# Dot product and diagonal of a step side by side on VectorE, and the second routing unit moved forward

## The diff under test

In the loop over steps VectorE now does the dot product and the diagonal of the same step next to each other; step 0 keeps its dot product ahead of the loop. The second unit is routed behind 9 steps where it was 12. Its queries stand on TensorE right behind step 3 and the transposes of the other tokens' x, its scores behind step 7. The queries and scores of units 2 and 3 are placed behind later steps, and ScalarE's order and the order of the PSUM banks follow. No work is added or removed.

```diff
@@ -85,7 +85,7 @@
 
 
 
-ROUTE_AFTER = (12, 8, 8)
+ROUTE_AFTER = (9, 8, 8)
 HALF_K = TOPK // 2
 
 
@@ -108,9 +108,10 @@
                  (("out", 0), "dve"), (("x1T", 0, 0), "act"), (("x1T", 0, 1), "dve"),
                  (("q", 0), "act"), (("qT", 0), "act"), (("out", 1), "dve_late"), (("sc", 0), "dve"),
                  *[(("x1", 0, r), "act") for r in range(QUARTERS)], (("x1T", 1, 0), "act"), (("x1T", 1, 1), "act"),
+                 (("q", 1), "act"), (("qT", 1), "act"), (("sc", 1), "dve"),
                  (("q", 2), "act"), *[(("x1", 1, r), "act") for r in range(QUARTERS)], (("ln2",), "act"),
-                 (("q", 1), "act"), (("qT", 1), "act"), (("sc", 1), "dve"),
-                 (("q", 3), "act"), (("qT", 2), "act"), (("sc", 2), "dve"), (("qT", 3), "act"), (("sc", 3), "dve"),
+                 (("qT", 2), "act"), (("sc", 2), "dve"),
+                 (("q", 3), "act"), (("qT", 3), "act"), (("sc", 3), "dve"),
                  (("y", 0), None), (("y", 1), None)])
     return jobs
 
@@ -731,40 +732,40 @@
             swap_stats(1, 1, late_pieces_ps)
             step(3)
             transposed_x1(1)
+            queries(1)
+            step(4)
+            step(5)
+            step(6)
+            transposed_queries(1)
+            step(7)
+            key_scores(1)
+            step(8)
             queries(2)
-            step(4)
             whole_rows(1)
             ln2_rows()
-            step(5)
-            step(6)
-            queries(1)
-            step(7)
-            step(8)
             step(9)
-            transposed_queries(1)
             step(10)
-            key_scores(1)
-            for s in range(11, TOPK + 1):
+            step(11)
+            transposed_queries(2)
+            step(12)
+            step(13)
+            key_scores(2)
+            for s in range(14, TOPK + 8):
                 step(s)
             queries(3)
-            step(TOPK + 1)
-            step(TOPK + 2)
-            step(TOPK + 3)
-            transposed_queries(2)
-            step(TOPK + 4)
-            step(TOPK + 5)
-            key_scores(2)
-            step(TOPK + 6)
+            step(TOPK + 8)
+            step(TOPK + 9)
+            step(TOPK + 10)
             transposed_queries(3)
-            step(TOPK + 7)
-            step(TOPK + 8)
+            step(TOPK + 11)
+            step(TOPK + 12)
             key_scores(3)
 
             def keep_warm(n):
                 for _ in range(n):
                     nc.tensor.matmul(warm_ps, ident, ident, start=True, stop=True)
 
-            for s in range(TOPK + 9, STEPS):
+            for s in range(TOPK + 13, STEPS):
                 if s == STEPS // 2:
                     for i in range(2):
                         open_job(("y", i))
@@ -890,28 +891,25 @@
             for j in range(2):
                 transposed_x1(1, j)
             gelus(4, 7)
+            queries(1)
+            transposed_queries(1)
+            gelus(7, ROUTE_AFTER[0])
             queries(2)
-            gelus(7, 8)
             whole_rows(1)
             evac(("ln2",), ln2_sb, bank(("ln2",)).rearrange("p (i n) -> p i n", i=2))
-            gelus(8, 10)
-            queries(1)
-            gelus(10, 11)
-            transposed_queries(1)
-            gelus(11, ROUTE_AFTER[0] + 1)
             gate_exponentials(1)
-            gelus(ROUTE_AFTER[0] + 1, TOPK + 3)
+            gelus(ROUTE_AFTER[0], 12)
+            transposed_queries(2)
+            gelus(12, TOPK + ROUTE_AFTER[1])
+            gate_exponentials(2)
+            gelus(TOPK + ROUTE_AFTER[1], TOPK + 11)
             queries(3)
-            gelus(TOPK + 3, TOPK + 6)
-            transposed_queries(2)
-            gelus(TOPK + 6, TOPK + ROUTE_AFTER[1] + 1)
             transposed_queries(3)
-            gate_exponentials(2)
-            gelus(TOPK + ROUTE_AFTER[1] + 1, NORM_AFTER + 1)
+            gelus(TOPK + 11, NORM_AFTER)
             ln_std(LN_2)
-            gelus(NORM_AFTER + 1, 2 * TOPK + ROUTE_AFTER[2] + 1)
+            gelus(NORM_AFTER, 2 * TOPK + ROUTE_AFTER[2])
             gate_exponentials(3)
-            gelus(2 * TOPK + ROUTE_AFTER[2] + 1, STEPS)
+            gelus(2 * TOPK + ROUTE_AFTER[2], STEPS)
             ln_std(LN_2 + 1)
 
             act.wait_ge(out_ready, 2)
@@ -1217,8 +1215,8 @@
                 u, k = divmod(s, TOPK)
                 if s == STEPS // 2 - 1:
                     evacuated(dve, ("x1", 1, QUARTERS - 1))
-                if s + 1 < STEPS:
-                    dot(s + 1)
+                if s:
+                    dot(s)
                 weigh(s)
                 if s == 2:
                     first_norm_stats(1)
```

## What the kernel has to compute

```python
def peer_ffn(x, w_q, sub_keys, expert_u, expert_v):
    q = (xt @ w_q).reshape(n_tok, PEER_HEADS, 2, D_SUBKEY)
    sc = jnp.einsum('thzd,hznd->thzn', q, sub_keys)
    top_v, top_i = lax.top_k(sc, PEER_TOPK)
    cand_s = top_v[:, :, 0, :, None] + top_v[:, :, 1, None, :]
    cand_i = top_i[:, :, 0, :, None] * N_KEYS + top_i[:, :, 1, None, :]
    ...
    best_s, pos = lax.top_k(cand_s, PEER_TOPK)
    e_idx = jnp.take_along_axis(cand_i, pos, axis=-1)
    gate = jax.nn.softmax(best_s, axis=-1)
    ...
        hidden = jnp.einsum('pd,pkd->pk', xb, expert_u[idx])
        act = jax.nn.gelu(hidden, approximate=False)
        return jnp.einsum('pk,pkd->pd', g * act, expert_v[idx])
```

## Where the time went without the edit

| what | before |
|---|---|
| median of three runs | 301.01 us |
| the profiled execution, its time | 300.92 us |
| span of its slowest core | 298.8 us |
| spans of the eight cores | 294.9 to 298.8 us |
| DVE, PE, POOL, ACT busy | 163.9, 172.3, 82.5, 58.9 us |
| read from HBM by that core | 92.47 MB |
| chain of work that ended last: DMA, PE, DVE | 49%, 29%, 10% |
| of it the transfers of the expert gathers | 46% |

### Its profile

How to read it: one execution, slowest core, us unless ns; L and a number is a source line. 1 busy time by engine, 2 the same in 40 slices (tenths; PEclk the granted TensorE clock), 3 DMA queues, 4 the chain that set the end, 5 groups by cost and what they waited for, 6 DMA issues and landing times.

```text
span 298.8 us, 4893 instructions; the slowest of 8 cores (294.9 to 298.8 us)
## 1 busy us (share of the span) xinstructions
PE 172.3 (58%) x1981; PEld 112.1 (38%) x1981; DVE 163.9 (55%) x479; ACT 58.9 (20%) x159; POOL 82.5 (28%) x92
## 2 busy tenths in 40 slices
PE   8799999999701499321864407353321633423983
PEld 8676548685400245211432205122110311212662
DVE  3680101833395555489743798547479755354362
ACT  2251203740320233112010221013012100000020
POOL 3000301300164215114832304523330743226100
PEclk9999999999955559855585555555555555555559
DMA  6999999999679999999999999999999999999960
GB/s 170 320 347 338 331 368 297 342 332 337 216 249 292 324 331 348 333 343 291 317 336 343 337 333 344 325 344 340 336 329 325 330 336 341 306 340 345 314 212 18
DMA packets 12893, 93.04 MB, mean 311 GB/s; under 512 B 1604, under 2 KB 1860, under 8 KB 3784
## 3 DMA queue, kind: packets, MB, share of 16 engines
q0 software_dynamic: 9520, 67.11, 67.3%
q1 hardware_dynamic: 3272, 25.56, 25.9%
q10 hardware_dynamic: 80, 0.07, 0.1%
HBM read 92.47 MB, written 0.26 MB: 310 GB/s over the span
## 4 chain that ended last, share of the span: by engine, by line
DMA 49%; PE 29%; DVE 10%; issue 7%; POOL 3%; SPq 1%; ACT 1%; DVEq 0%; POOLq 0%
DMA w_place<-in_experts,expert 46%; PE psum L468 6%; PE psum L475 6%; PE psum L711 3%; PE psum L672 3%; DMA w_place<-in_w_in 3%; POOL w_place L1303 3%; PE psum L612 2%; PE psum L522 2%; PE psum L765 2%; PE psum L499 1%; DVE o_place L1178 1%; DVE diag L1188 1%; SPq L372 1%; DVE top_i L1129 1%
## 5 line engine op out<-in xcount | busy, mean ns | idle before, releaser
L711 PE MATMUL psum<-w_place,diag 128*32 128x128 f32 x1024 | 63.6, 396 | 117.2 <-DVE diag L1188 117.2
L1303 POOL DMA_INDIRECT w_place<-in_experts,expert x67 | 73.5, 1097 | 148.7 <-PE psum L711 100.2
L711 PEld LDWEIGHTS psum<-w_place,diag 128*32 128x32 f32 x1024 | 36.3, 150 | 142.7 <-DVE diag L1188 140.0
L1178 DVE SCALAR_TENSOR_TENSOR o_place<-w_place,o_place 128x1024 f32<-128x1024 f32 x32 | 39.3, 1227 | 38.5 <-DMA w_place<-in_experts,expert 38.5
L1178 DVE SCALAR_TENSOR_TENSOR o_place<-w_place,x 128x1024 f32<-128x1024 f32 x32 | 39.2, 1225 | 33.4 <-DMA w_place<-in_experts,expert 33.2
L878 ACT ACTIVATE active<-hidden 128x1 f32<-128x1 f32 x64 | 12.9, 202 | 141.0 <-DVE o_place L1178 141.0
L468 PE MATMUL psum<-w_place,x_place 128*128 128x256 f32 (+1 forms) x80 | 20.2, 406 | 2.1 <-DMA w_place<-in_w_in 1.4
L1188 DVE TENSOR_SCALAR diag<-same_token,active,gate 128x32 f32<-128x32 f32 x64 | 19.1, 298 | 0.9 <-ACT active L878 0.8
L475 PE MATMUL psum<-x_place,w_place 128*128 128x128 f32 (+2 forms) x80 | 18.0, 382 | 0.0
L468 PEld LDWEIGHTS psum<-w_place,x_place 128*128 128x128 f32 x80 | 14.8, 190 | 6.8 <-DMA w_place<-in_w_in 2.3
L475 PEld LDWEIGHTS psum<-x_place,w_place 128*128 128x128 f32 x80 | 11.4, 191 | 5.9 <-issue 3.9
(11 more groups left out here) (174 smaller groups left out, 193.4 us busy)
## 6 DMA issues: line engine op xcount, KB each, us to landing
q_place<-in_wq SPq DMA_DIRECT2D x4, 2048.0 KB, 18.9
o_place<-in_w_out SPq DMA_DIRECT2D x1, 4096.0 KB, 44.4
w_place<-in_w_in SPq DMA_DIRECT2D x1, 3072.0 KB, 21.2
w_place<-in_w_in SPq DMA_DIRECT2D x2, 1536.0 KB, 29.8
q_place<-in_x_rolled SPq DMA_DIRECT2D x3, 512.0 KB, 10.1
w_place<-in_experts,expert POOLq DMA_INDIRECT x67, 17.5
w_place<-in_w_in SPq DMA_DIRECT2D x2, 512.0 KB, 7.7
w_place<-in_w_in SPq DMA_DIRECT2D x1, 1024.0 KB, 12.6
```

What stands on the lines that cost most here:

```text
L711: last = nc.tensor.matmul(y_of[2 * s // STEPS][rows(r), i, :], diag[:, s % DIAGS, :], ring[:, s % RING, at:at + HALF_WIDE], start=False, s ...
L1178: nc.vector.scalar_tensor_tensor(out=products[:, s % 2, :], in0=ring[:, s % RING, 0:D], scalar=1.0, in1=x1_of[2 * s // STEPS], op0=ALU.mul ...
L1303: return nc.gpsimd.indirect_dma_start(out=out, out_offset=None, in_=experts, element_offset=first, in_offset=bass.IndirectOffsetOnAxis(ap= ...
```

## A guess before measuring

The prediction took transfers to bound the expert steps, with gains only at the second unit's hole and behind the last transfer. From 301.0 us it subtracted 1.2 (hole) and 1.3 (end), giving 298.5 us, range 296.8 to 300.3.

## On the chip

New time over old: 0.9946, so faster.

The changed kernel takes 298.56 us, the median of 20 runs (297.68 us the lowest), against 300.35 us for the kernel before in as many. The ratio is 0.9946, with a 95% interval from 0.9932 to 0.9961, so it is 1.6 us faster (0.0054 x 300.35). A few executions fell in a slower state of the chip (309.44 us is one of these 20); ratios leave them out and medians do not, so that a ratio need not be the quotient of the two medians beside it. The profiled execution took 297.89 us. The median of the 20 runs of before lies 0.66 us under the 301.01 us of three runs that stood ahead of the prediction.

A forecast was written before the change was run, and what follows sets the result against it.

The forecast's parts named there:

- The transfers are the limit in the expert steps: Expert steps: a gather takes 3.1 us at 339 GB/s, VectorE's dot product and diagonal for it 1.23 and 0.33 us.
- The hole closes, 1.2 us: Second unit's routing: rates of 270 and 311 GB/s leave 1.4 us of transfers missing; 1.2 us of it is gained.
- Routing three steps sooner closes it: Second unit: routing after 9 steps, some three gathers sooner, closes nearly all of the 1.4 us of missing transfers.
- The end, 1.3 us of 2.5: Last steps: steps 61 and 62 reach TensorE a us or more sooner, gaining 1.3 of 2.5 us behind the last diagonal.
- The price, gelu waits, costs nothing: VectorE waits for the gelu: 1.8 us per dot product and diagonal, below 3.1; costs only some catching-up speed after routings.
- The rival of the prediction, 302.8 us: After a 10 us routing, slots come free 0.5 us per step later, queue thin three times: 302.8 us; chance of slower 0.06.

## Looking back

### Why the prediction was right, and where its terms were off

**The main cause.** The change removed two separate delays of about the same size; the runs do not rank them. One was in the last steps. Each diagonal stood behind the dot product of the next step, so TensorE began its last stretch of work late, and in that stretch stood eight products whose results are not used, which took 3.03 us on the slowest core. With the diagonals moved up in the last six steps alone the kernel took 298.99 us, 0.9965 of before (0.9939 to 0.9991), about 1.0 us. Leaving the order alone and taking out five of those eight products gave 298.36 us, 0.9969 of before (0.9947 to 0.9990). The mean time from the last diagonal to the statistics fell from 2.70 to 1.76 us in the first of them, to 1.31 us in the second, and to 1.55 us in the changed kernel. The other delay was a thinned queue of transfers at the routing of the second unit, on four of the eight cores: 1.1 us of transfer time in the mean, worth 0.5 to 0.7 us of time by the central values of the runs that closed it.

**The transfers are the limit in the expert steps: held.** With the second routing pushed back to 14 steps, and the order changed in the last six, the kernel took 305.08 us, 1.0201 of before. It had 7.6 us of transfer time missing around that routing where the same kernel with 12 steps had 1.5, took 6.7 us longer, and ended its last diagonal 5.1 us later in the mean of the cores. Time in which the queue is thin is paid for at the end for the most part. By the Trainium skill, "DMA: Bandwidth & Descriptors", section "Anatomy of one DMA — SWDGE (gpsimd) path", the DMA engines themselves wait for no semaphore, and the waiting is done by the sequencer that issues; the trace agrees in that GpSimd waited 19.07 us for the experts there while the engines' share fell to 0.04.

**The hole closes, 1.2 us: the mechanism held, the size was read from one core.** The prediction took the missing transfers from the rates of core 6, 270 and 311 GB/s in two stretches of 5 us. Over 130 to 145 us the cores of the kernel before ran at 289, 330, 330, 301, 292, 336, 307 and 334 GB/s, so that 1.1 us was missing in the mean and almost nothing on four of them. With the old order (the dot product of step s+1 ahead of the diagonal of step s) and only the new routing place the kernel took 0.9982 of before (0.9957 to 1.0008), a central value of 0.5 us that is not told from none. Added to a kernel that had the new order in its last six steps already, the new routing place brought 0.9965 of before down to 0.9940, 0.7 us, with intervals that overlap. The central values so put the hole at 0.5 to 0.7 us and the traces at 1.1 us of transfer time; the foretold 1.2 us is above all of them, but the timings do not exclude it.

**Routing three steps sooner closes it: true, but not needed.** With only the order changed and the routing left behind 12 steps, the rate in this stretch was 336 to 345 GB/s on every core, and the kernel took 298.32 us, 0.9959 of before (0.9933 to 0.9986). The prediction put the closing of the hole to the routing place and took the reordering for worth nothing until the last steps. Each of the two closes the hole by itself: routing three steps sooner alone brought the rate to 329 to 343 GB/s, and the new order alone starts the routing some 3 us sooner, since the dot product of step 12 and the wait for its gather no longer stand in front of it. The changed kernel at 0.9946 (0.9932 to 0.9961) is not told from the one with the new order alone, so the new routing place is not shown to add anything to it. The new places of the queries and scores of the third and fourth unit were never tried by themselves.

**The end, 1.3 us of 2.5: held, somewhat less, and on half of the cores by a wait one step earlier.** In time it is about 1.0 us, in the mean stretch 2.70 - 1.55 = 1.15 us. The prediction said that TensorE came late to the eight unused products because the diagonals of steps 61 and 62 stood behind the dot products of 62 and 63. TensorE in the kernel before, core 6:

```profile
285.80 1.08 PE L711 MATMUL psum<-w_place,diag 128*32 128x128 f32 x16 [1.38 <-DVE diag L1188]
...
288.39 1.08 PE L711 MATMUL psum<-w_place,diag 128*32 128x128 f32 x16
```

The first row is step 60 and the second step 61. The last diagonal TensorE stood waiting for was that of step 60, until 285.80; it stood behind the dot product of step 61. The diagonal of step 61 ended at 287.45, and TensorE took that step up at 288.39, straight behind three unused products at the low clock; from 285.80 to the end it never stood still for a diagonal. Cores 4, 5 and 7 show the same; cores 1, 2 and 3 waited last for the diagonal of step 61, as foretold, and core 0 alone for that of step 62 (0.78 us). So on the slowest core the lateness was that of an earlier diagonal than the prediction named, carried to the end by unused products. In the kernel after, on the same core, step 61 begins at 283.91, 3.55 us ahead of the end of the last diagonal, where that was 1.48 us.

The prediction counted only 1.3 us as the clock might rise later, and for the slowest core that doubt was right. The windows of the last steps on core 6 before, with the granted clock as the third number from the end:

```profile
289.40:292.30 2.90, 2.90 (x20) 2.84 (x16) 0.41 (x2) 1.42 (x2) 0.00 (x0) 0.64 0.02 10
292.30:293.50 1.20, 1.15 (x34) 0.81 (x32) 0.20 (x1) 0.00 (x0) 0.00 (x0) 1.00 0.00 0
```

And after:

```profile
284.90:288.60 3.70, 3.70 (x20) 3.49 (x16) 1.93 (x6) 1.69 (x3) 0.00 (x0) 0.50 0.43 159
288.60:290.50 1.90, 1.83 (x33) 1.39 (x32) 0.28 (x1) 0.00 (x0) 0.00 (x0) 0.59 0.00 0
```

Before, the last two steps ran at 2.4 GHz (clock 1.00), behind 2.9 us of unused products in which the clock rose (0.64 in the mean). After, the same products ran at 1.2 GHz throughout (0.50), took 3.79 us instead of 3.03, and the last two steps took 1.79 us instead of 1.08: 0.8 and 0.7 us of the gain went back there. Core 0 of the kernel after shows the other case, a granted clock of 1.00 from 284.90 us on, and the first statistics 0.59 us after the last diagonal (287.70):

```profile
286.05 1.38 PE L766 MATMUL psum<-ident 128*128 128x128 f32 x10 [0.22 <-DVE diag L1186]
287.36 1.20 PE L712 MATMUL psum<-w_place,diag 128*32 128x128 f32 x32
```

By the Trainium skill, "TensorE: Matmul & The Clock Gate", section "What's actually happening", the array's clock is held at 1.2 GHz and let go to 2.4 GHz by how busy the array has been of late; both levels are seen here, at the same place of the program on different cores.

**The price, gelu waits, costs nothing: held.** Behind a routing VectorE catches up on gathers that have landed. Three dot products of the kernel before there, 1.36 us apart:

```profile
138.86 1.23 DVE L1178 SCALAR_TENSOR_TENSOR o_place<-w_place,x 128x1024 f32<-128x1024 f32 x1
...
140.22 1.22 DVE L1178 SCALAR_TENSOR_TENSOR o_place<-w_place,x 128x1024 f32<-128x1024 f32 x1
...
141.57 1.22 DVE L1178 SCALAR_TENSOR_TENSOR o_place<-w_place,x 128x1024 f32<-128x1024 f32 x1
```

In the kernel after they are 1.71 us apart, with a wait of 0.27 us for ScalarE in each:

```profile
129.87 1.22 DVE L1176 SCALAR_TENSOR_TENSOR o_place<-w_place,x 128x1024 f32<-128x1024 f32 x1
...
131.37 0.30 DVE L1186 TENSOR_SCALAR diag<-same_token,active,gate 128x32 f32<-128x32 f32 x1 [0.27 <-ACT active L879]
131.58 1.22 DVE L1176 SCALAR_TENSOR_TENSOR o_place<-w_place,x 128x1024 f32<-128x1024 f32 x1
```

That is 0.35 us more a step and still far below the 3.1 us of a gather. The foretold 1.8 us from the start of a dot product to the end of its diagonal is what the last pair of the kernel after takes (285.66 to 287.46), though the row it was read from held two diagonals, of steps 62 and 63, and showed no wait for the gelu. With the old order in steps 0 to 57 and everything else as in the changed kernel, the time was 0.9940 of before (0.9915 to 0.9966) against 0.9946: no difference that intervals of 0.8 us to either side can tell. The rival of the prediction, 302.8 us by slots that come free later and a queue that runs thin three times, did not come true.

**The time itself.** 298.5 us was foretold and 298.56 measured, closer than the terms deserve. The foretold gain was 2.5 us from 301.01 us; the measured one is 1.6 us by the ratio, 1.8 us by the medians, from 300.35. A starting point 0.66 us too high and a sum 0.7 to 0.9 us too large nearly cancelled, which is luck.

### What to carry to other kernels

Where transfers set the pace, look for the worth of a consumer's reordering at the places where the queue runs thin and behind the last transfer; in between it only moved idle time about here, as far as the timings tell. Read such a hole on all cores before it is priced, as the slowest core of one profile may be one of the few that have it. Work that only keeps an engine's clock up belongs where the engine surely waits: here it stood in the way of the last two steps as soon as TensorE came to it late.

### What was not expected

- The hole at the second routing is uneven over the cores, 289 to 336 GB/s, though all run the same program. Their first expert gathers of the second unit go out within 1.4 us of each other (131.82 to 133.24 us), and the four with the hole are the four that issue last (132.97 us and later, the others by 132.53). A queue this close to dry is decided by less than half a us.
- The step from thin to dry is steep. Between 130 and 145 us, routing behind 9 or 12 steps in the new order leaves no hole to speak of, behind 12 in the old order one of 1.1 us of transfer time in the mean, and behind 14, in the old order up to step 57, one of 6.1 us, with 1.5 us more in the 10 us that follow.
- Five unused products of 128 columns in front of the last two steps cost about 0.9 us (0.0031 x 299.40; 0.3 to 1.6 us by the interval) in the kernel before, even though without them those two steps took 1.94 us at the low clock on its slowest core, against 1.08 us on the slowest core of before. Whether the changed kernel would gain by leaving them out was not tried.
